# Squares of seven tiles added on GpSimd before the column sums of the norms

**Profile.** The page is one execution under the profiler, slowest core; times in us unless marked ns, Lnnn a source line. Parts: engine busy times, 40 slices in busy tenths (PEclk is TensorE's granted clock), DMA queues, the critical chain, the costliest instruction groups (busy, mean ns, idle before and its releaser), DMA issues. The chain is left out here.

```text
span 2587.3 us, 32868 instructions
## 1 busy us (share of the span) xinstructions
PE 2491.5 (96%) x12932; PEld 2041.4 (79%) x12932; DVE 1294.6 (50%) x2164; ACT 1041.0 (40%) x2201; POOL 1106.8 (43%) x815
## 2 busy tenths in 40 slices
PE   7999999998999999989999999989999999899998
PEld 5788888777778888867888887777777788777886
DVE  4677774673341111156777646733376511466453
ACT  5555642543344223244556435433442332313332
POOL 2323233334546555423233233345465564234454
PEclk9999999999999999989999999999999999789999
DMA  3211112122222222221111122223124332362322
GB/s 128 65 50 50 50 42 73 58 74 66 90 68 95 97 90 98 73 75 58 50 58 49 42 65 66 66 66 106 65 90 136 124 100 97 101 174 86 98 90 81
DMA packets 76505, 207.56 MB, mean 80 GB/s; under 512 B 16704, under 2 KB 27712, under 8 KB 75840
## 3 DMA queue, kind: packets, MB, share of 16 engines
q1 hardware_dynamic: 76352, 205.47, 24.5%
HBM read 194.95 MB, written 10.49 MB: 79 GB/s over the span
## 5 line engine op out<-in xcount | busy, mean ns | idle before, releaser
L807 POOL TENSOR_TENSOR wL<-raw,wH 128x512 fp32r<-128x512 f32 x672 | 920.0, 1391 | 1239.9 <-ACT wH L800 1239.6
L800 ACT ACTIVATE wH<-raw 128x512 fp32r<-128x512 f32 x672 | 386.9, 623 | 806.9 <-PE ps L827 800.4
L825 PE MATMUL ps<-hH,wH 128*128 128x512 f32 (+1 forms) x1664 | 694.1, 417 | 10.1 <-DVE tmp L1590 3.9
L826 PE MATMUL ps<-hL,wH 128*128 128x512 f32 (+1 forms) x1664 | 663.6, 399 | 0.0
L827 PE MATMUL ps<-hH,wL 128*128 128x512 f32 (+1 forms) x1664 | 663.4, 399 | 0.0
L825 PEld LDWEIGHTS ps<-hH,wH 128*128 128x128 f32 (+1 forms) x1664 | 315.1, 189 | 83.5 <-issue 21.0
L827 PEld LDWEIGHTS ps<-hH,wL 128*128 128x128 f32 (+1 forms) x1664 | 313.9, 189 | 79.0 <-issue 2.3
L826 PEld LDWEIGHTS ps<-hL,wH 128*128 128x128 f32 (+1 forms) x1664 | 315.4, 190 | 62.5 <-issue 1.7
L825 PE MATMUL ps<-OH,wH 128*128 128x512 f32 x576 | 230.8, 401 | 4.5 <-DVE acc L1618 1.8
L827 PE MATMUL ps<-OH,wL 128*128 128x512 f32 x576 | 227.8, 395 | 0.0
L826 PE MATMUL ps<-OL,wH 128*128 128x512 f32 x576 | 227.8, 395 | 0.0
(11 more groups left out here) (378 smaller groups left out, 3513.9 us busy)
## 6 DMA issues: line engine op xcount, KB each, us to landing
raw<-w SPq DMA_DIRECT2D x345, 512.0 KB, 3.3
mats<-matsD SPq DMA_DIRECT2D x4, 1408.0 KB, 6.5
x<-xT SPq DMA_DIRECT2D x8, 256.0 KB, 8.1
matsD<-Cd SPq DMA_DIRECT2D x8, 256.0 KB, 2.5
matsD<-wide SPq DMA_DIRECT2D x4, 512.0 KB, 3.5
mats<-lagsD SPq DMA_DIRECT2D x32, 64.0 KB, 6.1
outT<-acc SPq DMA_DIRECT2D x8, 256.0 KB, 2.2
matsD<-tab SPq DMA_DIRECT2D x8, 128.0 KB, 1.8
```

What stands on the lines that cost most here:

```text
L800: act.activation(weights_at(slot)[0][:, k, :], raw[:, j % RAW, k, :], ACT.Copy).then_inc(high_done, 1)
L807: pool.tensor_tensor(low[:, k, :], raw[:, j % RAW, k, :], high[:, k, :].bitcast(F32), ALU.subtract).then_inc(low_done, 1)
L825: pe.matmul(out, wh, rH[:, t, :], start=(t == 0), stop=False)
L826: pe.matmul(out, wh, rL[:, t, :], start=False, stop=False)
```

**Starting point.**

| what | before |
|---|---|
| median of 3 runs | 2592.89 us (lowest 2591.66, highest 13602.46) |
| profiled execution, its own time | 2589.07 us |
| span of the profile | 2587.3 us |
| TensorE matmul busy | 2491.5 us (96%) |
| TensorE weight load busy | 2041.4 us (79%) |
| VectorE busy | 1294.6 us (50%) |
| ScalarE busy | 1041.0 us (40%) |
| GpSimd busy | 1106.8 us (43%) |
| TensorE idle in front of column sums, waiting for squares (line 868) | 19.4 us in 13 waits, 11.9 us of it in one |
| GpSimd idle ahead of low splits (line 807) | 1239.9 us |

**Task.**

```python
def rmsnorm(x, g):
    xf = x.astype(jnp.float32)
    y = xf * lax.rsqrt(jnp.mean(xf * xf, axis=-1, keepdims=True) + EPS)
    return (y * g.astype(jnp.float32)).astype(x.dtype)

def hybrid_layer(...):
    h = rmsnorm(x, pre_mix_g)
    proj = h @ w_in
    ...
    x = x + rmsnorm(mix, post_mix_g)
    h2 = rmsnorm(x, pre_mlp_g)
    ff = jnp.square(jax.nn.relu(h2 @ w_ff1)) @ w_ff2
    return x + rmsnorm(ff, post_mlp_g)
```

**Change tried.**

`square_adds` on GpSimd adds the squares of tiles 0 to 6 into one tile, `sq_total`, which lies in the buffer `rstdp`. `square_sums` on TensorE then makes the column sums of `sq_total` and of the last square, in place of eight `x_sum`. ScalarE's squares wait for the adds instead of the sums. This holds for four norms: the one in the middle of each layer (`square_adds(pool, 0)`, which stands in GpSimd's program at the list's entry "highs") and the one at the end of each layer (`square_adds(pool, 1)`). The very first norm keeps its eight sums. Semaphore declarations are left out below.

```diff
@@ -225,6 +225,7 @@
 BRANCH_STAGES = ["gate", "add", "high", "low"]
 
 N_STAGES = ["highs", "adds"]
+ADDED = KT - 2
 M_STAGES = ["relu", "square", "high", "low"]
 
 
@@ -668,6 +669,7 @@
         room = sb("room", [P, 11, SEQ])
 
         sq2 = room[:, 0, :]
+        sq_total = rstdp[:, :]
 
 
         def spread(where, name):
...
@@ -849,9 +851,19 @@
                 else:
                     act.wait_ge(x_ready, added * KT + t + 1)
                 act.activation(hH[:, t, :], x[:, t, :], ACT.Copy, scale=gain(t)).then_inc(h_high, 1)
-                if t >= 2:
+                if t >= 2 and added is None:
                     act.wait_ge(ssq_done, n + t - 1)
+                elif t >= 2:
+                    act.wait_ge(sq_added, ADDED * added + max(1, t - 2))
                 act.activation(sq[:, t % 2, :], x[:, t, :], ACT.Square).then_inc(sq_done, 1)
+
+        def square_adds(pool, n):
+
+            for t in range(1, KT - 1):
+                pool.wait_ge(sq_done, n * KT + t + 1)
+                if t > 1:
+                    pool.wait_ge(sq_added, n * ADDED + t - 1)
+                pool.tensor_tensor(sq_total, sq[:, 0, :] if t == 1 else sq_total, sq[:, t % 2, :], ALU.add).then_inc(sq_added, 1)
 
         def adds_and_lows(v, post_gain, gain, n, lows):
 
@@ -873,6 +885,13 @@
             pe.wait_ge(sq_done, base + t + 1)
             column_sums(pe, sq[:, t % 2, :], t, KT).then_inc(ssq_done, 1)
 
+        def square_sums(pe, n):
+
+            pe.wait_ge(sq_added, ADDED * (n + 1))
+            column_sums(pe, sq_total, 0, 2)
+            pe.wait_ge(sq_done, KT * (n + 1))
+            column_sums(pe, sq[:, (KT - 1) % 2, :], 1, 2).then_inc(ssq_done, 1)
+
         def post_sums(pe, early, late):
             pe.wait_ge(tile_stage, early)
             column_sums(pe, sq[:, 1, :], 0, 2)
@@ -904,8 +923,8 @@
             v.wait_ge(done, n)
             v.reciprocal(normc[:, which + 1, :], normc[:, which, :]).then_inc(ready, 1)
 
-        def pre_vector(v, n):
-            gather(v, PRE, KT, pre_sum)
+        def pre_vector(v, n, parts=2):
+            gather(v, PRE, parts, pre_sum)
             inverse_root(v, PRE, root_done, n, pre_col)
             v.wait_ge(rstd_ready, n)
 
@@ -1216,7 +1235,10 @@
                             pool.wait_ge(mlp_stage[o], M[o].before(j, s))
                             pool.tensor_tensor((OL, SL)[c % 2][:, t, :], mlp[o][:, :], (OH, SH)[c % 2][:, t, :].bitcast(F32),
                                                ALU.subtract).then_inc(mlp_stage[o], 1)
+                        elif kind == "N" and s == "highs":
+                            square_adds(pool, 0)
                     next_low(pool, NEXT_SLOT, HALVES * (len(LT_TILES) - 1) + 1)
+                    square_adds(pool, 1)
 
                 @block.scalar
                 def _(act):
@@ -1372,7 +1394,7 @@
                 @block.vector
                 def _(v):
                     v.wait_ge(params_in, 16)
-                    pre_vector(v, 1)
+                    pre_vector(v, 1, KT if layer == 0 else 2)
                     for kind, j, s in L_ORDERS[layer]:
                         if kind == "Z":
                             if s in ("dt", "mag", "sines") or s.rstrip("0123") in Z_DMA + ("kmm", "kcopy"):
@@ -1560,7 +1582,7 @@
                             o = j[1] % 2
                             v.wait_ge(mlp_stage[o], M[o].before(j, s))
                             if j == ("f1", 0):
-                                v.wait_ge(ssq_done, KT)
+                                v.wait_ge(ssq_done, 1)
                                 pre_vector(v, 2)
                             v.wait_ge(tile_done, L_AT[j] + 1)
                             v.scalar_tensor_tensor(out=mlp[o][:, :], in0=ps[:, L_BANK[L_AT[j]], :], scalar=0.0, in1=rstd[:, :],
@@ -1673,8 +1695,8 @@
                                 pe.wait_ge(h_low, s + 1)
                             m = 16 if kd_ == "ab" else P
                             products(pe, L_SLOT[j], s, ps[0:m, L_BANK[j], :], rH, rL, KT, width=m)
-                            if tile == OPENING[-1] and s < PARTS - 2 or tile == OPENING[0] and s >= PARTS - 2:
-                                x_sum(pe, 0, s)
+                            if tile == OPENING[0] and s == PARTS - 1:
+                                square_sums(pe, 0)
                         elif kind == "Z" and s.startswith("kmm"):
                             c = int(s[-1])
                             pe.wait_ge(coef_stage, Z.before(j, s))
@@ -1807,8 +1829,7 @@
                             ins.then_inc(tile_stage, 1)
                     post_sums(pe, E.end(("f2", LT_TILES[-1][1] - 1)), E.end(LT_TILES[-1]))
                     row_form(pe, POST_R, post_col, 2, post_ready)
-                    for t in range(KT):
-                        x_sum(pe, KT, t)
+                    square_sums(pe, 1)
             clear_all()
 
 
```

More of the change, by code:

```diff
@@ L756, in build @@
                  "gate_stage", "gram_stage", "inverse_stage", "scan_stage", "window_even", "window_odd", "mlp_even", "mlp_odd", "coef_stage", "x_ready", "sq_done", "h_high", "h_low",
-                 "ssq_done", "root_done", "rstd_ready", "params_in", "rope_done", "x_scaled", "post_col", "pre_col", "pre_row", "pre_sum", "post_sum", "coef_in", "sum_done", "post_root",
+                 "ssq_done", "root_done", "rstd_ready", "params_in", "rope_done", "x_scaled", "post_col", "pre_col", "pre_row", "pre_sum", "sq_added", "post_sum", "coef_in", "sum_done", "post_root",
                  "post_ready", "input_in", "out_done", "setup", "out_ready", "state_stage", "y_stage", "branch_even", "branch_odd", "mats_out", "mats_even", "mats_odd", "u_out", "u_even", "u_odd", "y_out", "y_in")
@@ L764, in build @@
         (high_done, low_done, tile_done, tile_stage, gate_stage, gram_stage, inverse_stage, scan_stage, window_even, window_odd, mlp_even, mlp_odd, coef_stage, x_ready,
-         sq_done, h_high, h_low, ssq_done, root_done, rstd_ready, params_in, rope_done, x_scaled, post_col, pre_col, pre_row, pre_sum, post_sum, coef_in, sum_done, post_root,
+         sq_done, h_high, h_low, ssq_done, root_done, rstd_ready, params_in, rope_done, x_scaled, post_col, pre_col, pre_row, pre_sum, sq_added, post_sum, coef_in, sum_done, post_root,
          post_ready, input_in, out_done, setup, out_ready, state_stage, y_stage, branch_even, branch_odd, mats_out, mats_even, mats_odd, u_out, u_even, u_odd, y_out, y_in) = [sems[n] for n in names[RAW:]]
```

**Estimate beforehand.** TensorE was taken to bound the stretch between output projection and feed-forward part. Losses of 2 x 8.5 us in the middles and 2 x 3.5 us at the layer ends made 24 us: 2616 us, range 2598 to 2629.

**After the run.** Change in run time: +1.1%.

The changed kernel takes 2618.15 us (median of 4 runs, 2618.02 to 2621.26), inside the forecast range and near its 2616 us. The kernel before took 2592.27 us in the median of the 4 runs beside it (one of them took 13602.46 us) and 2588.93 us in the median of the 15 runs that stand beside the experiments; the change costs 26 us against the first and 29 us against the second. The ratio measured, 1.0114 with a 95% interval of 1.0101 to 1.0127, leaves out slow runs such as that of 13602.46 us, and it fits the second (2618.15 / 2588.93 = 1.0113) better than the first (1.0100). The profiled execution took 2621.26 us, 3 us more than the other three, and its span is 2619.5 us.

The account below looks back on a forecast made before the run.

Parts of the forecast that it names:

- a loss of 24 us: Whole kernel: 2 x 8.5 us in the middles of the layers plus 2 x 3.5 us at their ends.
- The stall in the middle of the layers: Middle of each layer: six adds precede the fourth tile's low split; TensorE stops after nine matmuls near 737 until near 747.
- 8.5 us per layer: Middle of each layer: 6 to 7 us lost on TensorE, plus 2 us for VectorE slowed beside GpSimd.
- the point that the forecast reckoned to: Layer 0, after seventy-five matmuls, sums and the row form: ends near 769 instead of 762.34.
- about 14 us: Middle of layer 0: first low part of the input at 733.1, TensorE going on after its stop near 747.
- the allowance of 2 us: Middle of each layer: 2 us added because VectorE slows beside GpSimd.
- VectorE's term: Middle of each layer: VectorE slows beside GpSimd, 1.68 us for an addition; 2 us added.
- The forecast's 742.7 us: Middle of layer 0: seventh tile ready near 742.7, from first low part at 733.1 and tiles 2.05 us apart.
- the forecast's 2 us: Middle of each layer: after its stop TensorE runs at the low clock for some microseconds, costing about 2 us.
- The saving: Middle of each layer: six of eight groups of sums leave TensorE, about 5 us per layer if nothing else moved.
- The layer ends: Each layer's end: two sums, 1.87 us each, behind each other where one stood, about 1.5 us, and 2 us of contention.
- The total of 3.5 us: Each layer's end: about 1.5 us for sums behind each other and 2 us of contention, counted twice.

**Why the prediction was right, and where its terms were off.**

The main cause is the place of the adds in GpSimd's program: put behind the low split that TensorE needs next, with nothing else changed, they gave 2590.86 us instead of 2618.15 us. The forecast of 2616 us, a loss of 24 us, stood on that place. The loss measured is 26 us against the 2592.27 us of the runs beside it and 29 us against the 2588.93 us of the later 15 runs of the kernel before; some of its terms were off in size, and one part of the time was not in it.

**The stall in the middle of the layers.** The forecast read from the build's list that the six adds would stand ahead of the low split of the fourth of the four weight tiles that open the feed-forward part, so that TensorE would stop after nine matmuls until the seventh tile of x was squared. The trace after shows just that: 13.1 us and 12.8 us of waiting for this split in the two layers. With the adds put behind that split both waits are gone, and the kernel is 27 us faster than with the change as made and level with the kernel before (ratio 1.0007, 0.9998 to 1.0017). With the order kept and the adds cut from 512 to 8 columns, so that the sums leave out most of the squares, it still took 2605.09 us, and TensorE still waited 9.3 us: the wait belongs to the place in the program, about 70% of it even with next to no adding.

**The size of that loss.** Forecast were 6 to 7 us and 2 us for VectorE slowed beside GpSimd, 8.5 us per layer. The stretch from the row form of the norm behind the output projection (four small matmuls that turn its factor into a row) to the row form of the next norm grew by 8.9 and 10.3 us; from the first opening matmul to the point that the forecast reckoned to, layer 0 lost 10.2 us. TensorE went on 17.0 us behind its first opening matmul, where about 14 us had been reckoned before the allowance of 2 us. VectorE's term was the one too small: the last add was reckoned to begin 10.9 us behind the first opening matmul, and did so with adds of 8 columns, which leave VectorE's additions at 0.69 us; with adds of 512 columns it began 13.8 us behind it, 2.9 us later. (The forecast's 742.7 us for the seventh tile of x is five intervals of 2.05 us behind the second tile, ready at 732.4 us before the change, and not six behind 733.1 us.) After the wait TensorE ran at the lower of its two clock levels. Stretches of the changed kernel (length, busy time of TensorE's matmuls, weight loads, VectorE, ScalarE, GpSimd, then the granted clock, DMA share and GB/s):

```profile
735.50:748.00 12.50, 0.00 (x0) 0.00 (x0) 12.36 (x14) 5.67 (x10) 8.24 (x6) 0.61 0.00 0
748.40:752.00 3.60, 3.57 (x9) 2.85 (x10) 2.21 (x2) 0.22 (x2) 1.67 (x1) 0.52 0.24 50
752.00:766.00 14.00, 14.00 (x62) 11.39 (x61) 0.00 (x0) 0.00 (x0) 0.00 (x0) 1.00 0.07 26
```

While TensorE stood, the granted clock fell, and the first 3.6 us of work after the wait went at 0.52, near the level of 1.2 GHz; its matmuls there start 0.43 us apart, and 0.23 us at the level of 2.4 GHz. Nine matmuls at 0.2 us more in layer 0, and eleven in layer 1, are the forecast's 2 us.

**The saving.** Six groups of sums less were to give 5 us per layer. With the stall taken away the same stretches, from row form to row form, were 5.9 and 4.7 us shorter than before the change. The term was right. It is inside the loss too: 29.2 us from the first opening matmul to the forecast's end point before, less 4.9 us of sums, with 13.1 us of wait and 1.8 us at the lower clock, make 39.2 us, and 39.4 us were measured.

**The layer ends.** At the end of each layer the forecast had 1.5 us for two groups of sums in a row and 2 us of VectorE slowed. From the second group of sums of the norm behind the feed-forward part to the row form of the next layer's first norm the ends lost 3.7 and 3.9 us. The total of 3.5 us was met by luck, since one part was too large by about as much as the other was too small. In the changed kernel the sums in a row cost nothing: the sum of the total runs while ScalarE still works on the last square, and the second one starts 0.06 us behind that square (1135.49 us, then 1135.55 us, in layer 0). VectorE makes up the loss: its chain from the first scaling to the last low part of x took 20.9 us beside GpSimd's adds and 16.7 us before. With the adds in the middle moved and those at the ends cut to 8 columns, the ends were back at 26.6 and 28.4 us (26.6 and 28.3 before), at 2581.66 us in all.

What slows VectorE is seen instruction by instruction in the middle of layer 0, GpSimd (POOL) and then VectorE (DVE) after the change:

```profile
734.64 1.28 POOL L866 TENSOR_TENSOR rstdp<-rstdp,sq 128x512 f32<-128x512 f32 x1 [0.74 <-ACT sq L858]
737.82 1.81 POOL L866 TENSOR_TENSOR rstdp<-rstdp,sq 128x512 f32<-128x512 f32 x1 [1.90 <-ACT sq L858]
739.86 1.45 POOL L866 TENSOR_TENSOR rstdp<-rstdp,sq 128x512 f32<-128x512 f32 x1 [0.23 <-ACT sq L858]
```

```profile
737.82 0.69 DVE L838 TENSOR_TENSOR x<-x,acc 128x512 f32<-128x512 f32 x1
738.43 1.75 DVE L842 SCALAR_TENSOR_TENSOR hL<-x,par,hH 128x512 fp32r<-128x512 f32 x1
740.11 0.73 DVE L835 SCALAR_TENSOR_TENSOR acc<-acc,par,ps 128x512 f32<-128x512 f32 x1
```

GpSimd's add that begins at 737.82 us takes 1.81 us instead of the 1.28 us of one that had no such neighbour at its start, and ends at 739.63 us. VectorE's addition begins at the same moment and takes its usual 0.69 us. The next instruction of VectorE, with two SBUF operands, ends 0.55 us after the add, having taken 1.75 us instead of 0.74 us. The one behind it reads PSUM and SBUF and takes its usual 0.73 us, though GpSimd's next add (739.86 us) runs beside it. So in these rows the add and an instruction of VectorE with two SBUF operands go one after the other, not at half speed side by side. The Trainium skill says it that way: its page "SBUF — State Buffer", section "SBUF: two separate sides", calls the pair of ports that VectorE and GpSimd share "an exclusive lock, not a bandwidth split", held for the whole instruction, against VectorE's instructions with two SBUF inputs. The trace agrees, with the 1.75 us and the 0.73 us just named.

**What was not foreseen.** In the second block TensorE waits once more for a low split, 2.0 us after the change, behind a weight tile that lands later: ScalarE waits 6.7 us for it, 3.8 us before. The time from the row form of that block's first norm to the end of the span was 2.7 to 5.7 us longer in all four kernels with the adds at the layer ends (those of 8 columns too) and 0.6 us longer in the one without them; the forecast put it at nothing. What delays that transfer was not tried and stays open.

With the adds behind the low split and the layer ends as they were, the kernel took 2576.95 us, 0.46% below the kernel before (ratio 0.9954, 0.9939 to 0.9969). The sums taken off TensorE were worth something in the middle of the layers, where TensorE set the pace, and nothing at their ends, where VectorE did.

**What to carry to other kernels.**

Work moved to an idle engine goes into that engine's program at one place. Here the low split behind that place waited for all the inputs of the work, and TensorE with it, 13 us in each layer: look for the next instruction behind it that the busy engine needs, before counting the engine's idle time as free. Where the order comes out of a list scheduler, read the ties. And ask where the busy engine really is busy: at the layer ends its sums, 1.87 us each, fitted between tiles that came 2.05 us apart, so taking them off gained nothing, and the helper slowed VectorE, which set the pace, from 16.7 to 20.9 us.

**What the runs showed of the hardware beyond that.**

An add of 128x8 on GpSimd took 0.75 us and one of 128x512 with no VectorE instruction of two SBUF operands at its start 1.28 us, so more than half of the full add's time is left when almost none of its work is.

The granted clock fell a second time in the changed kernel, to a mean of 0.73 between 766.0 and 772.3 us, where TensorE did sums, a row form and matmuls in turn; the kernel with the adds behind the low split did the same sums and row form at 752 to 755 us at a granted clock of 1.00, and its matmuls behind them start 0.23 us apart. Why the clock fell in the one and not in the other was not tried.
